# One queue for the first loads, shorter level products, and pooled mixing moved forward

### What is the reference?

```python
h = jnp.einsum('bsd,de->bse', x, w_in[l]) + b_in[l]
qa, fa, ia, ub, qc, kc, vc, z = _split_columns(h)
o_a = hgrn2_mixer(qa, fa, ia, lower_bounds[l], a_norm_gain[l])
o_b = pool_mixer(ub, pool_w[l], pool_scale[l])
o_c = swa_sink_mixer(qc, kc, vc, attn_sinks[l])
mix = jnp.concatenate([o_a, o_b, o_c], axis=-1) * jax.nn.silu(z.astype(jnp.float32))
y = jnp.einsum('bse,ed->bsd', mix.astype(dtype), w_out[l]) + b_out[l]
x = layer_norm(ALPHA * x + y, ln_gain[l], ln_bias[l]).astype(dtype)
...
# in hgrn2_mixer, within a chunk (scores between tokens t and s <= t, per head):
scores = jnp.einsum('bnthd,bnshd,bntshd->bnhts', qf, k, decay_ts)
# in pool_mixer:
mixed = jnp.einsum('bsgi,gio->bsgo', pooled, pool_w.astype(f32))
return mixed.reshape(bsz, seq, B_WIDTH) * pool_scale.astype(f32)
```

### What does the change do?

All nine first pieces are issued by SyncE, in the order of the list FIRST. The products of levels 1, 2 and 3 take only the first 112, 96 and 64 key tokens of a chunk as their stationary operand, and the masked copies read only those rows. The loops of the logits and the attention products are turned round, so that the key-value head j changes faster than e. The two pooled mixing steps stand behind Q 2 and G 7 in the lists of TensorE and ScalarE, instead of around G 6; one norm step of ScalarE changes places with a split. Cut out below are lines of ScalarE's list that are only wrapped anew.

```diff
--- before.py
+++ after.py
@@ -47,6 +47,8 @@
 TILES = len(STARTS)
 KEND = NEAR + CHUNK
 
+KEY_ROWS = (P, 112, 96, 64)
+
 UNDERFLOW = -104.0
 
 
@@ -80,7 +82,6 @@
          ("w", 0, slice(512, 1024)), ("w", 1, slice(0, 512)), ("x", 2, slice(0, WIN)), ("w", 1, slice(512, 1024)),
          ("x", 3, slice(WIN, 2 * WIN))]
 FIRST_PAIRS = 2
-X_ON_ACT = 1
 
 
 def first_of(kind, k, cols=None):
@@ -206,26 +207,26 @@
         unit CQ 1 0; turn 3; unit CQ 1 1; near_state; branch; unit B 0 0; unit B 0 1; unit CK 0 0; unit CK 0 1; unit Q 0 0;
         unit Q 0 1; logits 0; logits 1; unit G 0 0; unit G 0 1; unit CV 0 0; unit CV 0 1; p_turn 0; unit Q 1 0; unit Q 1 1;
         chunk_scores 0 0; v_turn; p_turn 1; chunk_scores 0 1; attend 0; unit B 1 0; attend 1; unit B 1 1; chunk_out 0 0;
-        unit Q 2 0; unit Q 2 1; chunk_out 0 1; chunk_scores 1 0; chunk_scores 1 1; unit G 7 0; unit G 7 1; unit Q 3 0;
-        unit Q 3 1; chunk_out 1 0; unit G 2 0; unit G 2 1; chunk_out 1 1; chunk_scores 2 0; chunk_scores 2 1; norm 0;
-        unit G 1 0; unit G 1 1; norm 1; chunk_out 2 0; unit G 5 0; chunk_out 2 1; unit G 5 1; unit G 4 0; unit G 4 1;
-        unit G 3 0; unit G 3 1; chunk_scores 3 0; norm 2; chunk_scores 3 1; pool_mix 0; unit G 6 0; pool_mix 1;
-        chunk_out 3 0; unit G 6 1; chunk_out 3 1; unit O 0 0; unit O 0 1; norm 3; unit O 1 0; unit O 1 1; unit O 2 0;
-        unit O 2 1; unit O 3 0; unit O 3 1; unit O 4 1; unit O 5 1; unit O 6 1; unit O 7 1""",
+        unit Q 2 0; unit Q 2 1; pool_mix 0; chunk_out 0 1; chunk_scores 1 0; chunk_scores 1 1; unit G 7 0; unit G 7 1;
+        pool_mix 1; unit Q 3 0; unit Q 3 1; chunk_out 1 0; unit G 2 0; unit G 2 1; chunk_out 1 1; chunk_scores 2 0;
+        chunk_scores 2 1; norm 0; unit G 1 0; unit G 1 1; norm 1; chunk_out 2 0; unit G 5 0; chunk_out 2 1; unit G 5 1;
+        unit G 4 0; unit G 4 1; unit G 3 0; unit G 3 1; chunk_scores 3 0; norm 2; chunk_scores 3 1; unit G 6 0; chunk_out 3 0;
+        unit G 6 1; chunk_out 3 1; unit O 0 0; unit O 0 1; norm 3; unit O 1 0; unit O 1 1; unit O 2 0; unit O 2 1; unit O 3 0;
+        unit O 3 1; unit O 4 1; unit O 5 1; unit O 6 1; unit O 7 1""",
     "act": """
         split_high 4; split_high 5; split_high 6; take_forget 0; take_forget 1; take_forget 2; forget 0; forget 1; log 0;
...
         take G 0; split_high 17; sigmoid 1; logits 1; split_high 18; p_turn 0; take CV 0; split_high 19; take Q 1; v_turn;
         sigmoid 2; p_turn 1; attend 0; attend 1; split_high 20; take B 1; chunk_out 0 0; mix 0; split_high 21; take Q 2;
-        chunk_out 0 1; exponentials 2 0; sigmoid 3; exponentials 2 1; take G 7; split_high 22; take Q 3; sigmoid 4;
-        split_high 23; chunk_out 1 0; split_high 24; take G 2; chunk_out 1 1; sigmoid 5; exponentials 3 0; norm 0;
-        sigmoid 6; split_high 25; take G 1; exponentials 3 1; chunk_out 2 0; chunk_out 2 1; take G 5; split_high 26;
-        sigmoid 7; sigmoid 8; split_high 27; norm 1; take G 4; split_high 28; norm 2; take G 3; pool_mix 0; mix 1;
-        sigmoid 9; sigmoid 10; chunk_out 3 0; pool_mix 1; take G 6; chunk_out 3 1; mix 2; mix 3; mix 4; mix 5; sigmoid 11;
-        norm 3; split_high 29; split_high 30; mix 6; mix 7; split_high 31; split_high 32; split_high 33; spread 0; spread 1""",
+        pool_mix 0; chunk_out 0 1; exponentials 2 0; sigmoid 3; exponentials 2 1; take G 7; pool_mix 1; split_high 22;
+        take Q 3; sigmoid 4; split_high 23; chunk_out 1 0; split_high 24; take G 2; chunk_out 1 1; sigmoid 5;
+        exponentials 3 0; norm 0; sigmoid 6; split_high 25; take G 1; exponentials 3 1; chunk_out 2 0; chunk_out 2 1;
+        take G 5; split_high 26; sigmoid 7; sigmoid 8; split_high 27; norm 1; take G 4; norm 2; split_high 28; take G 3;
+        mix 1; sigmoid 9; sigmoid 10; chunk_out 3 0; take G 6; chunk_out 3 1; mix 2; mix 3; mix 4; mix 5; sigmoid 11; norm 3;
+        split_high 29; split_high 30; mix 6; mix 7; split_high 31; split_high 32; split_high 33; spread 0; spread 1""",
     "dve": """
         split_low 4; split_low 5; split_low 6; take_forget 0; take_forget 1; take_forget 2; forget 0; forget 1; scan 0;
         split_low 7; end_sums 0; split_low 8; scan 1; end_sums 1; take_forget 3; forget 2; differences 0; split_low 9;
@@ -405,8 +406,7 @@
                 return dst, src
 
             for i in range(len(FIRST)):
-                if i != X_ON_ACT:
-                    sp.dma_start(*load_first(i)).then_inc(first_in[i], 16)
+                sp.dma_start(*load_first(i)).then_inc(first_in[i], 16)
             for j in range(FIRST_PAIRS, 4):
                 load(j)
                 sp.dma_start(landing[:, j * 2 * WIN:(j + 1) * 2 * WIN], xt[j]).then_inc(x_raw_in[j], 16)
@@ -618,9 +618,9 @@
                     pe.wait_ge(sem["values_taken"], TILES)
                 else:
                     pe.wait_ge(sem["near_ready"], 1)
-                for j in range(KV):
-                    r = slice(j * HD, j * HD + HD)
-                    for e in range(2):
+                for e in range(2):
+                    for j in range(KV):
+                        r = slice(j * HD, j * HD + HD)
                         at = p * P + e * HD
                         mm = nc.tensor.matmul(logit(p, j, e), qt[r, 2 * at:2 * at + P], kt_[r, at:at + P], start=True, stop=True)
                 mm.then_inc(sem["logits_done"], 1)
@@ -679,7 +679,8 @@
                 for n, lv in list(enumerate(LEVELS))[1:]:
                     level = hb[f"lv{n}"]
                     upper = level[:, t].rearrange("d (g two t) -> d g two t", two=2, t=lv)[:, :, 1, :]
-                    mm = nc.tensor.matmul(sc[:, P + 64 * n:P + 64 * n + 64], level[:, t], upper, start=True, stop=True)
+                    keys = slice(t.start, t.start + KEY_ROWS[n])
+                    mm = nc.tensor.matmul(sc[0:KEY_ROWS[n], P + 64 * n:P + 64 * n + 64], level[:, keys], upper, start=True, stop=True)
                 mm.then_inc(sem["scores_done"], 1)
 
             def chunk_out(h, c):
@@ -779,8 +780,6 @@
                 own_steps[0] += 1
                 return 1
 
-            kind, kk, cols = FIRST[X_ON_ACT]
-            act.dma_start(landing[:, kk * WIN:(kk + 1) * WIN], xt[kk // 2, :, cols]).then_inc(first_in[X_ON_ACT], 16)
             act.preload_act_table_set("natural_log_exp_and_others")
 
             def split_high(n):
@@ -1263,9 +1262,10 @@
                     cols = slice(P + 64 * n, P + 64 * n + 64)
                     for c in range(2):
                         dve.wait_ge(sem["score_step"], score_steps[0] - (1 if n < 2 or c == 0 else 0))
-                        dst = sct[c][:].rearrange("s (g two t) -> s g two t", two=2, t=lv)[:, :, 1, :]
-                        ins = nc.vector.copy_predicated(dst, masks[:, cols].rearrange("s (g t) -> s g t", t=lv),
-                                                        banks[2 + c][:, cols].rearrange("s (g t) -> s g t", t=lv))
+                        s = slice(0, KEY_ROWS[n])
+                        dst = sct[c][s, :].rearrange("s (g two t) -> s g two t", two=2, t=lv)[:, :, 1, :]
+                        ins = nc.vector.copy_predicated(dst, masks[s, cols].rearrange("s (g t) -> s g t", t=lv),
+                                                        banks[2 + c][s, cols].rearrange("s (g t) -> s g t", t=lv))
                         ins.then_inc(sem["score_step"], counted_score()) if n < 2 else ins.then_inc(sem["scores_taken"], 1)
 
             def advance_state(h):
```

More of the change, by code:

```diff
@@ L215 @@
+        unit G 4 0; unit G 4 1; unit G 3 0; unit G 3 1; chunk_scores 3 0; norm 2; chunk_scores 3 1; unit G 6 0; chunk_out 3 0;
+        unit G 6 1; chunk_out 3 1; unit O 0 0; unit O 0 1; norm 3; unit O 1 0; unit O 1 1; unit O 2 0; unit O 2 1; unit O 3 0;
+        unit O 3 1; unit O 4 1; unit O 5 1; unit O 6 1; unit O 7 1""",
     "act": """
         split_high 4; split_high 5; split_high 6; take_forget 0; take_forget 1; take_forget 2; forget 0; forget 1; log 0;
-        split_high 7; mean_weights; log 1; split_high 8; take_forget 3; forget 2; end_exp 0; split_high 9; forget 3; end_exp 1; log 2;
@@ L218 @@
-        log 3; split_high 10; turn 0; exponentials 0 0; end_exp 2; split_high 11; exponentials 0 1; turn 1; end_exp 3;
-        turn 2; split_high 12; take CQ 0; turn 3; take CQ 1; split_high 13; near_state; branch; split_high 14; take B 0;
-        exponentials 1 0; exponentials 1 1; split_high 15; take CK 0; split_high 16; take Q 0; logits 0; sigmoid 0;
+        split_high 7; mean_weights; log 1; split_high 8; take_forget 3; forget 2; end_exp 0; split_high 9; forget 3;
+        end_exp 1; log 2; log 3; split_high 10; turn 0; exponentials 0 0; end_exp 2; split_high 11; exponentials 0 1; turn 1;
@@ L221 @@
+        end_exp 3; turn 2; split_high 12; take CQ 0; turn 3; take CQ 1; split_high 13; near_state; branch; split_high 14;
+        take B 0; exponentials 1 0; exponentials 1 1; split_high 15; take CK 0; split_high 16; take Q 0; logits 0; sigmoid 0;
```

(1 more changed line is left out.)

### What did one profiled run look like?

How to read it: one execution, slowest core, us unless ns; L and a number is a source line. 1 busy time by engine, 2 the same in 40 slices (tenths; PEclk the granted TensorE clock), 3 DMA queues, 4 the chain that set the end, 5 groups by cost and what they waited for, 6 DMA issues and landing times.

```text
span 156.1 us, 2686 instructions; the slowest of 8 cores (153.4 to 156.1 us)
## 1 busy us (share of the span) xinstructions
PE 143.9 (92%) x941; PEld 130.1 (83%) x941; DVE 123.5 (79%) x297; ACT 106.0 (68%) x250; POOL 0.7 (0%) x5
## 2 busy tenths in 40 slices
PE   6289999999999999999999999999999899999930
PEld 2079999877777999999999999999999798788920
DVE  1084685519999699698989699989998889999983
ACT  3085561999996885668988469789996989720110
POOL 1000000000000000000000000000000000000000
PEclk9959999999999999999999999999999999999995
DMA  4899899970643008864447240412472999700033
GB/s 61 212 341 309 238 342 265 190 259 22 187 103 122 0 0 195 260 229 139 134 105 201 104 132 2 139 38 97 134 275 96 285 327 229 276 4 0 0 136 134
DMA packets 8258, 24.67 MB, mean 158 GB/s; under 512 B 1328, under 2 KB 2096, under 8 KB 8240
## 3 DMA queue, kind: packets, MB, share of 16 engines
q1 hardware_dynamic: 8096, 24.22, 51.3%
q10 hardware_dynamic: 144, 0.23, 0.9%
HBM read 23.40 MB, written 1.05 MB: 157 GB/s over the span
## 4 chain that ended last, share of the span: by engine, by line
PE 85%; DMA 4%; ACT 4%; DVE 3%; issue 1%; DVEq 0%; ACTq 0%
PE bank L529 31%; PE bank L555 14%; PE bank L544 14%; PE bank L484 14%; DMA raw<-w 4%; PE bank L682 2%; ACT w_hi L792 2%; PE bank L678 1%; PE bank L708 1%; PE bank L602 1%; PE bank L707 1%; PE bank L589 1%; DVE w_lo L1023 1%; PE bank L625 1%; PE bank L647 1%
## 5 line engine op out<-in xcount | busy, mean ns | idle before, releaser
L529 PE MATMUL bank<-xt_hi,w_hi 128*128 128x256 f32 (+2 forms) x144 | 42.6, 296 | 0.0
L529 PE MATMUL bank<-xt_hi,w_lo 128*128 128x256 f32 (+2 forms) x144 | 41.2, 286 | 0.0
L529 PE MATMUL bank<-xt_lo,w_hi 128*128 128x256 f32 (+2 forms) x144 | 41.2, 286 | 0.0
L1023 DVE TENSOR_TENSOR w_lo<-raw,w_hi 128x1024 fp32r<-128x1024 f32 x28 | 33.9, 1220 | 8.7 <-ACT w_hi L792 8.2
L792 ACT ACTIVATE w_hi<-raw 128x1024 fp32r<-128x1024 f32 x28 | 29.4, 1053 | 14.1 <-PE bank L529 7.5
L529 PEld LDWEIGHTS bank<-xt_hi,w_hi 128*128 128x128 f32 x144 | 27.4, 190 | 0.5 <-issue 0.3
L529 PEld LDWEIGHTS bank<-xt_lo,w_hi 128*128 128x128 f32 x144 | 27.4, 191 | 0.1
L529 PEld LDWEIGHTS bank<-xt_hi,w_lo 128*128 128x128 f32 x144 | 27.4, 190 | 0.0
L484 PE MATMUL bank<-xt_hi,w_hi 128*128 128x448 f32 x32 | 9.4, 395 | 3.7 <-ACT xt_hi L797 3.7
L544 PE MATMUL bank<-w_hi,xt_hi 128*96 128x512 f32 (+1 forms) x32 | 12.6, 395 | 0.0
L544 PE MATMUL bank<-w_lo,xt_hi 128*96 128x512 f32 (+1 forms) x32 | 12.6, 392 | 0.0
(11 more groups left out here) (162 smaller groups left out, 309.3 us busy)
## 6 DMA issues: line engine op xcount, KB each, us to landing
raw<-w SPq DMA_DIRECT2D x32, 512.0 KB, 5.0
prep<-xr SPq DMA_DIRECT2D x2, 512.0 KB, 8.6
out<-prep SPq DMA_DIRECT2D x4, 256.0 KB, 2.1
landing<-xt SPq DMA_DIRECT2D x2, 448.0 KB, 10.3
raw<-w SPq DMA_DIRECT2D x3, 256.0 KB, 7.5
kc<-consts SPq DMA_DIRECT2D x1, 755.0 KB, 11.7
landing<-xt SPq DMA_DIRECT2D x3, 224.0 KB, 7.1
decay<-b_out SPq DMA_DIRECT2D x1, 512.0 KB, 7.9
```

Source lines behind the costliest of these rows:

```text
L529: mm = nc.tensor.matmul(o, wx[:, c], xx[:, kt, toks], start=(kt == 0 and step == 0), stop=(kt == KT - 1 and step == 2))
L1023: nc.vector.tensor_tensor(lo, raw[n % RAWS][:], hi.bitcast(F32), ALU.subtract).then_inc(sem["w_lo"], 1)
```

### How fast was the old version?

| what | value |
|---|---|
| time, median of 3 runs | 157.56 us (155.72 to 158.24) |
| the profiled execution | 157.88 us, its slowest core's span 156.1 us |
| spans of the 8 cores | 153.4 to 156.1 us |
| PE (TensorE products) busy | 143.9 us, 92% |
| DVE (VectorE) busy | 123.5 us, 79% |
| ACT (ScalarE) busy | 106.0 us, 68% |
| first real product, core 3 (slowest) | at 8.58 us |

### Did it help?

New time over old: 1.0072, so slower.

The changed kernel takes 158.21 us (median of 20 runs) against 158.54 us before (20 runs): nothing of the 2.15 us summed up ahead was gained. The ratio is 1.0072, with a 95% interval of 1.0041 to 1.0104, and leaves out runs more than 1.5% above the fastest of their kernel, which are 2 of 20 for the changed kernel but 13 of 20 before. The mean of all 20 before is 158.3 us, against 158.2 us for the 18 kept of the changed kernel. So the times show no gain, and a loss of anything between nothing and 0.7%.

What follows compares the result with a forecast made beforehand. The matrix engine (TensorE) was taken to bound the kernel. Gains of 0.4, 0.75, 0.3 and 0.7 us sum to 2.15 us, with 0.4 us given back, for 155.8 us, range 154.4 to 157.2 us.

Steps and rivals of the forecast that it cites:

- The level products: Score chunks: dropping 16, 32 and 64 weight columns at 0.42 ns each, 8 chunks, two passes, gains 0.75 us.
- The pooled mixing: TensorE's 0.7 us wait at the pooled products goes, both pooled tiles being written by 93.7 us; 0.7 us gained.
- The start: First real product: x no longer shares engines with weights but is issued 0.4 us later; 0.4 us gained, estimated.
- The turned loops: Logits and attention products, about 2.4 us in all: neighbours can use different row or column groups; 0.3 us gained.
- What is given back: VectorE, busy 21.5 of 23 us in the last stretch, lets 0.4 us of the gains be given back.
- most likely way to a slower kernel: At the start, single queue delivers x 1.5 us later, clock low, VectorE passing on nothing of the rest: 159.0 us.

### Why was the prediction wrong?

It forecast 155.8 us, 1.1% faster, from four gains. The kernel came out at 158.21 us beside 158.54 us for the kernel before, and 0.7% slower by the ratio: nothing was gained. One us of the distance to the forecast is not the change: the kernel before, forecast from at 157.56 us (3 runs), itself has a median of 158.54 us over 20. The main cause is that the two largest terms of the forecast gained nothing: the shorter level products made TensorE's stretch 0.41 us longer instead of 0.75 us shorter, and moving the pooled products left it as it was instead of 0.7 us shorter (46.00 us against 45.99 us), each change made alone in the kernel before. Together they put 0.43 us more between the first score product and the first output product, 46.42 us against 45.99 us, on every core.

**The level products, forecast at 0.75 us gained.** This is the step that failed most. Its price, 0.42 ns for a weight column, came from comparing a row of six products of 128 columns with a row of eight attention products of 64. That second row holds a step back to full width: 202 ns from the start of its last product to that of the next wide one. Between products of like width the price is twice as high, 112 ns at 128 columns and 85 ns at 96, or 0.84 ns a column; what was left out is the step to 64 columns and back. In the changed kernel the widths go 128, 112, 96, 64 and back to 128 in every chunk. Two chunks in its chain of waits (core 0) show it, with the level products at L683 and the 128 wide product of the next chunk at L678:

```profile
92.64 0.58 PE bank L683 x6
93.22 0.52 PE bank L678 x2
93.74 0.58 PE bank L683 x6
```

Before, the first two took 0.61 and 0.38 us: 0.99 us, now 1.10 us. Put alone into the kernel before, the shorter products lengthened the time from the first score product to the first output product by 0.41 us. With the coarsest level at 96 columns instead of 64, a chunk took 712 ns instead of 942 (833 before), so it is the step to 64 and back that costs, and not narrowing as such. Only one chunk gained: behind the second stand the attention products, 64 wide themselves, and there the step had been paid before too (from its first score product to the first attention product, 1.035 us fell to 0.91 us).

The Trainium skill says in "TensorEngine Tiling (Array Packing)", section "Key Properties", that changing the tiling mode drains TensorE, and lists modes of 128, 64 and 32 columns in the section "Available Configurations". The traces fit that: 112 and 96 columns cost nothing extra, the entry to 64 takes 178 ns against 112 ns. That a drain is what takes this time is a reading; the runs show the price and not the drain.

**The pooled mixing, forecast at 0.7 us gained.** The wait of 0.7 us at these products did go, and they were ready for their new places. The step that failed is that TensorE would end sooner by the length of this wait: the wait was slack, not loss. Between the last scores and the last chunk's output TensorE depends on VectorE: the score copies, steps for the gates, the low half of a unit of weights (1.2 us) and the state, 4.1 us in a row in the changed kernel (120.40 to 124.48 us on core 3). TensorE's own work there is 3.8 us now that the pooled products are taken out (from 120.30 us, two halves of G 6 and the first chunk's output), and it waits 0.4 us for the state:

```profile
PE bank L708 <- DVE state L1274: 0.4, 1, 0.4
```

That VectorE sets the time there is borne out by the kernel with the coarsest level at 96 columns: TensorE came to this place sooner and waited 0.7 us instead of 0.4 us. With the lists of steps alone changed, the stretch up to the last score product grew by 0.83 us, for the pooled products in their new places, and the one behind it shrank by 0.82 us.

**The start, forecast at 0.4 us gained, as an estimate.** The first weights were split (made into halves, for which they must have landed) at 3.3 us instead of 5.4 us on the mean of the cores, but x no sooner: 5.67 us against 5.68 us. The product needs both, and began at 6.39 us in both kernels. The step that failed is that x would gain from having the engines to itself; in one queue it is issued later and stands behind the weights. Only the spread changed, the latest core from 8.58 to 7.30 us. With x given back to ScalarE's queue in the changed kernel, the ratio to before was 1.0062 (0.9997 to 1.0127) against 1.0072, and TensorE reached its first product of the values at 27.85 us against 27.97 us, so the queue shows neither loss nor gain.

The Trainium skill says in "DMA: Bandwidth & Descriptors", section "Queues, rings and completion order", that a DMA engine takes turns between its queues packet by packet. The traces fit that for the weights: on the mean of four traces each they were split at 3.2 us with one queue and at 4.7 us with x in a queue beside them.

**The turned loops, forecast at 0.3 us gained.** The size was off: 0.10 us, all of it in the logits (1.19 to 1.09 us), whose stretch shrank by the same 0.10 us (51.42 to 51.32 us on most cores); attention stayed at 0.6 us. The turned loops were not run alone.

**What is given back, forecast at 0.4 us.** VectorE being nearly full behind 110 us was rightly seen as the limit, but it took the whole 0.8 us of the pooled move, and not a share of the sum. On top of that the end after the last product went from 6.82 to 7.30 us on the mean. Over all traces it took 7.20 us with the new lists of steps (five kernels, eight cores each) and 6.91 us with the old (three kernels), so 0.3 us of it is likely theirs. The profile shows waits that fit, of VectorE for the last weights' high half, on core 3:

```profile
DVE xt_lo L1022 <- ACT xt_hi L791: 1.6, 1, 1.6
```

The same core before had none. The norm's gain and bias are issued later against the first output product, and the last weights are queued behind them. But with the two issued sooner this wait fell to 0.2 us at most while another came up (2.0 us on one core), and the end stayed at 7.30 us. And with only the lists of steps changed the two were issued just as late, yet one core of eight waited more than 0.2 us. What sets the longer end is therefore open.

**What the whole adds up to.** The traces show 0.43 us more from the score products to the output, 0.10 us less in the logits, and about 0.3 us more at the end, 0.6 us in all. The later executions fit that: in 17 of two kernels that keep the rest of the change (one with x in ScalarE's queue, one with gain and bias issued sooner), none with a core's granted clock under 0.96, the mean span of the cores was 154.7 us, against 154.1 us in 16 such executions of the kernel before beside them (0.3 to 0.9 us longer, 95%). The slowest core sets the time and scatters more: on the same executions the time is 0.6 us longer with an interval that reaches zero, and the ratio of the kernel with gain and bias sooner was 0.999 (0.9949 to 1.0031). So a small loss is likely, and 0.7% is more than the traces account for. What the forecast named as its most likely way to a slower kernel, x later by 1.5 us in one queue, did not happen: the first x tile was split 0.3 us later on the mean of four traces each.

### What carries over to other kernels?

A price per column or row taken by comparing two rows of the chain can hide a step that one of them pays at its end; compare starts of single products of one width, and before a product is narrowed, look at what stands on both sides of it, keep to widths that cost no switch (96 columns here and not 64), and read the next row of the chain as well. A wait in front of a step is worth its length only if what comes next does not wait for another engine: work taken out of such a gap just shows the longer chain beneath, so count the other engine's chain first. A transfer that comes sooner gains nothing while its partner in the same product comes as late as ever.

### What did the runs show of the hardware that was not expected?

- Stepping from 96 to 64 weight columns and back to 128 costs about 0.2 us in all against staying at 96 (942 ns against 712 ns a chunk), and half of it appears at the products of full width behind. 112 and 96 columns run at 85 to 99 ns where 128 take 112 ns.
- The first products after the start ran at half pace on some cores, as at the lower of the clock's two levels (1.2 GHz), though the view of the granted clock read 1.00 there; on such a core the trace has no record of the clock yet (before 10.7 us on core 6 of the changed kernel). On core 6 of the changed kernel, which began at 5.48 us, groups of four took 1.83, 1.70 and 1.70 us, up to 10 us; on core 3, which began at 6.47 us, 1.05, 0.97 and 0.98 us. Core 3, though it then waited 1.1 us for weights, came to the values at 27.3 us and core 6 at 27.4 us. On these two cores a start 1 us sooner was thus worth nothing.
- With two queues the first weights came at 4.7 us on the mean and with one at 3.2 us (four traces each), while the x tile, of nearly twice the size, moved by less than 0.3 us.
